# Stick-breaking attention with five weight buffers and logits issued four segments ahead

## What was changed

Two more E buffers are put into the second raw weight tile, so segments cycle through five. Until the attention ends all raw tiles of its weights but the first four use the first raw tile, each load waiting for the split of the tile before. Logits are issued for `at + 4`; VectorE, ScalarE and GpSimd follow one segment further ahead. The first three key pages of the next pair move one or two slots earlier (23, 24, 26 to 22, 23, 24), the fourth from 27 to 26. The two raw loads of the pair after move later in SyncE's order, and the output product's further tiles are loaded only after the last weight transpose. Reads of E and of the raw tile elsewhere follow by index (not shown).

```diff
-              23: ("page", 1, 0), 24: ("page", 1, 1), 25: ("vtok", 1, 2), 26: ("page", 1, 2), 27: ("page", 1, 3),
+              22: ("page", 1, 0), 23: ("page", 1, 1), 24: ("page", 1, 2), 25: ("vtok", 1, 2), 26: ("page", 1, 3),
...
+        E += [RAW[1][:, 4 * i:4 * i + 4, :].rearrange("p k c -> p (k c)") for i in range(2)]
...
+        def raw_of(m):
+
+            return RAW[0 if TB["c"] + 4 <= m <= TB["c"] + 3 * NPAIR + 1 else m % 2]
...
-                    sp.wait_ge(w_split, 2 * m + 1)
+                    sp.wait_ge(w_split, 2 * m + (3 if m > TB["c"] + 4 else 1))
                     src = w_c[:, hp + NPAIR * j] if hp < NPAIR else w_co[:, j]
-                    sp.dma_start(RAW[m % 2][:], src).then_inc(w_raw[m % 2], 16)
+                    sp.dma_start(raw_of(m)[:], src).then_inc(w_raw[m % 2], 16)
...
                         tile(hp + 1, 2)
-                        tile(hp + 2, 0)
                     key_store(hp, 1)
...
-                        tile(hp + 2, 1)
                         spread_keys(hp + 1, 2)
                     for n in (0, 1):
                         key_pages(hp + 1, n)
                     value_pages(hp, 3)
                     if hp < NPAIR - 1:
+                        tile(hp + 2, 0)
                         spread_keys(hp + 1, 1)
                         for n in (2, 3, 4, 5):
                             key_pages(hp + 1, n)
                         value_pages(hp + 1, 0)
+                        tile(hp + 2, 1)
                         spread_keys(hp + 1, 0)
...
+                    sp.wait_ge(wt_tr, NSEG)
...
-                for at in range(-1, NSEG):
-                    G = at + 1
+                for at in range(-2, NSEG):
+                    G = at + 2
...
+                        nc.gpsimd.tensor_tensor(E[G % 5][:, 0:w], E[G % 5][:, 0:w], L[G % 3][:, 0:w],
                                                 ALU.mult).then_inc(w_ready, 1)
...
-                    if 11 <= s < 19 and hp < NPAIR - 1:
-                        split_part(hp + 1, 2, s - 11)
+                    if 10 <= s < 18 and hp < NPAIR - 1:
+                        split_part(hp + 1, 2, s - 10)
...
-                    if at and at + 1 < NSEG:
-                        decayed(at + 1)
+                    if at + 2 < NSEG:
+                        decayed(at + 2)
...
-                    if at + 3 < NSEG:
-                        softplus(at + 3)
+                    if at == 0:
+                        softplus(3)
+                    if at + 4 < NSEG:
+                        softplus(at + 4)
...
-                    if G >= 3:
-                        dve.wait_ge(wt_tr, G - 2)
+                    if G >= 5:
+                        dve.wait_ge(wt_tr, G - 4)
+                    elif G >= 3:
+                        dve.wait_ge(w_split, 2 * TB["c"] + 11)
...
-                    if at + 3 < NSEG:
-                        logit(at + 3)
-                    if 0 <= at + 2 < NSEG:
-                        if seg_of(at + 2)[1] in "BCF":
-                            dve.wait_ge(s_ready, at + 2)
-                        suffix(at + 2)
+                    if at + 4 < NSEG:
+                        logit(at + 4)
+                    if 0 <= at + 3 < NSEG:
+                        if seg_of(at + 3)[1] in "BCF":
+                            dve.wait_ge(s_ready, at + 3)
+                        suffix(at + 3)
...
-                    if at + 3 < NSEG:
-                        logits(at + 3)
+                    if at == 0:
+                        logits(3)
+                    if at + 4 < NSEG:
+                        logits(at + 4)
```

More of the change, by code:

```diff
@@ L725, in split_part @@
                         pool.wait_ge(d_mm, 3 * n0 + unit_of(0, "q", 2) + 5 if m == n0 + 2 else 3 * m + 1)
-                    nc.gpsimd.tensor_tensor(WH[s][:, k, :], RAW[s][:, k, :], zero[:].to_broadcast([P, 1, P]),
+                    nc.gpsimd.tensor_tensor(WH[s][:, k, :], raw_of(m)[:, k, :], zero[:].to_broadcast([P, 1, P]),
                                             ALU.add).then_inc(w_part, 1)
                     pool.wait_ge(w_part, 8 * (3 * hp + j - 2) + part + 1)
-                    rest = nc.gpsimd.tensor_tensor(WL[s][:, k, :], RAW[s][:, k, :], WH[s][:, k, :].bitcast(F32),
+                    rest = nc.gpsimd.tensor_tensor(WL[s][:, k, :], raw_of(m)[:, k, :], WH[s][:, k, :].bitcast(F32),
                                                    ALU.subtract)
@@ L740, in place_queries @@
                         pool.wait_ge(z_mm, seg_at(hp - 1, "C", 1, 0) + 1)
-                        pool.wait_ge(w_ready, seg_at(hp - 1, "C", 1, 0) + 1)
+                        pool.wait_ge(w_ready, PER_PAIR * (hp - 1) + 24 + 3)
                     for h in range(2):
@@ L760, in attention_pool @@
                         pool.wait_ge(decay, G + 1)
-                        nc.gpsimd.tensor_tensor(E[G % 3][:, 0:w], E[G % 3][:, 0:w], L[G % 3][:, 0:w],
+                        nc.gpsimd.tensor_tensor(E[G % 5][:, 0:w], E[G % 5][:, 0:w], L[G % 3][:, 0:w],
                                                 ALU.mult).then_inc(w_ready, 1)
@@ L1001, in softplus @@
                     w = keys_of(seg_of(G)[1], seg_of(G)[3])[1]
-                    e, l = E[G % 3][:, 0:w], L[G % 3][:, 0:w]
+                    e, l = E[G % 5][:, 0:w], L[G % 3][:, 0:w]
                     act.wait_ge(zc, G + 1)
@@ L1480, in logit @@
                     w = keys_of(kind, i)[1]
-                    e, z = E[G % 3][:, 0:w], banks[G % 2][:, 0:w]
+                    e, z = E[G % 5][:, 0:w], banks[G % 2][:, 0:w]
                     dve.wait_ge(z_mm, G + 1)
-                    if G >= 3:
-                        dve.wait_ge(wt_tr, G - 2)
+                    if G >= 5:
+                        dve.wait_ge(wt_tr, G - 4)
+                    elif G >= 3:
+                        dve.wait_ge(w_split, 2 * TB["c"] + 11)
                     if kind == "A":
@@ L1518, in attention_dve @@
                     pages_turned(0, n)
-                for at in range(-3, NSEG + 2):
-                    if at == -2:
+                for at in range(-4, NSEG + 2):
+                    if at == -3:
                         pages_turned(0, 2)
@@ L1960, in turn_weights @@
                     for x in range(w // P):
-                        last = t.transpose(banks[2 + G % 2][:, P * x:P * x + P], E[G % 3][:, P * x:P * x + P], ident[:])
+                        last = t.transpose(banks[2 + G % 2][:, P * x:P * x + P], E[G % 5][:, P * x:P * x + P], ident[:])
                     last.then_inc(wt_tr, 1)
```

## The computation

```python
def stick_breaking(q, k, v, bias, q_pos, k_pos):
    z = jnp.einsum('nqhd,nkhd->nhqk', q, k) * (C_HEAD_DIM ** -0.5) + bias[None, :, None, None]
    mask = (k_pos[None, :] < q_pos[:, None])[None, None]
    log_beta = jax.nn.log_sigmoid(z)
    log_1m = jnp.where(mask, jax.nn.log_sigmoid(-z), 0.0)
    rest = lax.cumsum(log_1m, axis=3, reverse=True) - log_1m
    w = jnp.where(mask, jnp.exp(log_beta + rest), 0.0)
    return jnp.einsum('nhqk,nkhd->nqhd', w, v)
```

## Where the time went without the edit

| what | us |
|---|---|
| median of 3 runs (lowest to highest) | 3134.83 (3134.53 to 3136.26) |
| profiled execution, its time | 3135.41 |
| its span | 3133.6 |
| TensorE busy in the span | 2958.9 (94%) |
| VectorE / ScalarE / GpSimd busy | 1597.0 / 970.5 / 1265.8 |
| TensorE busy in 1880 to 2010 us (middle of the attention) | 123.77 of 130 |
| TensorE / VectorE busy in 2140 to 2160 us (last pair) | 15.36 / 17.38 of 20 |
| granted TensorE clock in 1880 to 2010, 2160 to 2180 | 1.00, 0.74 |

### One profiled run, no edit

One profiled execution on the slowest core, in us unless ns is written; L12 is line 12 of the kernel. 1 busy time (PEld: TensorE's weight loads), 2 busy tenths in 40 slices (PEclk: granted clock), 3 DMA queues, 4 the chain that ended last, 5 costly groups with the idle time before them and its releaser, 6 DMA issues.

```text
span 3133.6 us, 53248 instructions
## 1 busy us (share of the span) xinstructions
PE 2958.9 (94%) x20056; PEld 2783.1 (89%) x20056; DVE 1597.0 (51%) x2291; ACT 970.5 (31%) x1952; POOL 1265.8 (40%) x1028
## 2 busy tenths in 40 slices
PE   6999999999999999997999999997989999999996
PEld 6999988899999999986787788775979999999995
DVE  3565667833322212375777777777682232321236
ACT  2324331211001001025777777777031101100102
POOL 4222222133333333315667667765313333333330
PEclk8999998999999999998999999998999999999998
DMA  3111110233434434313454454443111111111111
GB/s 100 41 42 35 41 40 29 88 128 127 148 127 145 136 129 146 107 54 102 117 143 127 131 144 130 121 133 102 34 34 41 47 47 47 47 40 47 47 40 56
DMA packets 380996, 269.47 MB, mean 86 GB/s; under 512 B 12452, under 2 KB 376689, under 8 KB 378804
## 3 DMA queue, kind: packets, MB, share of 16 engines
q1 hardware_dynamic: 371764, 263.03, 27.8%
q10 hardware_dynamic: 9088, 4.52, 0.5%
HBM read 243.71 MB, written 82.51 MB: 104 GB/s over the span
## 4 chain that ended last, share of the span: by engine, by line
PE 81%; DVE 8%; ACT 4%; issue 2%; POOL 2%; DMA 1%; SPq 1%; DVEq 0%; ACTq 0%; POOLq 0%
PE bank L1725 61%; PE bank L1887 6%; PE bank L1961 2%; PE bank L1902 2%; PE bank L1981 2%; POOL E L761 1%; PE bank L1748 1%; PE bank L1951 1%; PE bank L2093 1%; DVE E L1490 1%; DVE R L1612 1%; ACT L L1014 1%; DVE L L1500 1%; ACT E L1004 1%; PE bank L1939 1%
## 5 line engine op out<-in xcount | busy, mean ns | idle before, releaser
L693 POOL TENSOR_TENSOR WH<-RAW,zero 128x1024 fp32r<-128x1024 f32 (+1 forms) x170 | 318.2, 1872 | 1464.4 <-PE bank L1725 1384.4
L1725 PE MATMUL bank<-XH,WH 128*128 128x352 f32 x2688 | 879.9, 327 | 18.5 <-DVE XL L1625 7.1
L1725 PE MATMUL bank<-XH,WL 128*128 128x352 f32 x2688 | 867.6, 323 | 0.0
L1725 PE MATMUL bank<-XL,WH 128*128 128x352 f32 x2688 | 867.5, 323 | 0.0
L1725 PEld LDWEIGHTS bank<-XH,WH 128*128 128x128 f32 x2688 | 509.3, 189 | 23.7 <-issue 19.5
L1725 PEld LDWEIGHTS bank<-XH,WL 128*128 128x128 f32 x2688 | 510.4, 190 | 0.5
L1725 PEld LDWEIGHTS bank<-XL,WH 128*128 128x128 f32 x2688 | 508.7, 189 | 0.0
L1725 PE MATMUL bank<-HH,WH 128*128 128x352 f32 x1344 | 437.5, 326 | 9.5 <-POOL WL L696 6.3
L1664 DVE TENSOR_TENSOR HF<-SG,bank 128x352 f32<-128x352 f32 x132 | 68.6, 521 | 721.9 <-PE bank L1725 713.6
L1725 PE MATMUL bank<-HH,WL 128*128 128x352 f32 x1344 | 435.0, 324 | 0.0
L1725 PE MATMUL bank<-HL,WH 128*128 128x352 f32 x1344 | 434.8, 324 | 0.0
(11 more groups left out here) (279 smaller groups left out, 4430.0 us busy)
## 6 DMA issues: line engine op xcount, KB each, us to landing
k_by_sample<-in_cache_k_dram SPq DMA_DIRECT2D x64, 512.0 KB, 4.8
v_by_sample<-in_cache_v_dram SPq DMA_DIRECT2D x64, 512.0 KB, 5.8
PK<-k_by_sample SPq DMA_DIRECT2D x128, 256.0 KB, 3.1
PV<-v_by_sample SPq DMA_DIRECT2D x128, 256.0 KB, 4.2
RAW<-in_ffn_w_gate_dram SPq DMA_DIRECT2D x44, 512.0 KB, 3.7
RAW<-in_ffn_w_up_dram SPq DMA_DIRECT2D x44, 512.0 KB, 3.7
RAW<-in_ffn_w_down_dram SPq DMA_DIRECT2D x32, 512.0 KB, 3.9
RAW<-in_ab_w_in_dram SPq DMA_DIRECT2D x24, 512.0 KB, 3.7
```

Of the source, the lines that this page charges most:

```text
L693: nc.gpsimd.tensor_tensor(WH[slot][:, 0:kb, :], RAW[slot][:, 0:kb, :], zero[:].to_broadcast([P, kb, P]), ALU.add).then_inc(w_split, 1)
L1725: last = t.matmul(to[:, 0:CW], w[slot][:, k, :], x[:, k, CH[c]], start=n == 0, stop=n == 3 * kb - 1)
```

## Expected

TensorE was taken to bound most of the attention, and the chain from transpose back to transpose the last pair. From 3135 us, minus 16 for depth, plus 24 for the page wait, gave 3143 us, between 3118 and 3163.

## On the chip

New time over old: 1.0222, so slower.

The changed kernel takes 3203.24 us, the median of 4 runs (3201.62 to 3206.78), against 3135.55 us before. The ratio is 1.0222, with a 95% interval of 1.021 to 1.0234: slower by 67.7 us.

The account below looks back on a forecast made before the run.

Parts of the forecast that it names:

- The wait itself: Slot 24 of each pair: TensorE stands an estimated 4.7 us until the third key page, issued behind the spreading, lands.
- The way to the other side: Strongest counter-case: VectorE stacks earlier relative to TensorE, page wait falls to 1 us a pair, 20 us of waits vanish: 3122 us.
- I take 3.5 us as lost in each of seven pairs, as some waits vanish behind it: Slot 24's wait for the third key page, counted below its estimated 4.7 us: 24 us lost in all.
- I add nothing for it: Spreading of the last key part, behind a raw tile and wanted one step earlier: no cost counted.
- The deeper queue covers that: The raw tile's later loads delay GpSimd's splits, but the deeper segment queue was to hide this: no cost counted.
- About 16 us of it as gained: Attention: extra depth removes about 16 us of TensorE's 26.1 us wait for GpSimd's weights.
- The later loads for the output product: After the attention: these loads fall behind TensorE's first products there, with no cost counted.

## Review

### Why the prediction was right in its cause and wrong in its size

The kernel was forecast slower at 3143 us, between 3118 and 3163; it took 3203.24 us, a loss of 67.7 us where 8 were forecast. **The main cause is the one that was forecast: the third key page of the next pair, moved to slot 24, is loaded behind the spreading of the second key part, so that TensorE stands 5.0 us in each pair.** With that one load issued ahead of the spreading the changed kernel took 3158.88 us, 44.4 of the 67.7 us less; with the new slots alone, in a kernel otherwise as before, it took 47.4 us more.

What failed are the sizes of four terms of the sum: 24 us for the page wait measured 44.4; nothing for the next spreading measured 12.5; nothing for the later raw loads measured 13.3; and of the 16 us that the depth was to gain about 2.5 are left, by an estimate below.

**The wait itself: right.** It was put at 4.7 us, from the end of the stacking, the issues of the spreading and 3.1 us for a page; the trace has 5.00, and 4.9 to 5.1 in all seven pairs. The way to the other side, that VectorE stacks earlier relative to TensorE and the wait falls to 1 us, came true only by 0.7 us in the pairs read: the stacking ended 0.76 us before TensorE came to slot 24 (1953.05 and 1953.81), and 0.04 us before it with the new slots alone (1933.15 and 1933.19), where the waits are 5.5 to 5.9 us.

**"I take 3.5 us as lost in each of seven pairs, as some waits vanish behind it": the largest error of size.** The term was 24 us and measured 44.4, or 6.3 us a pair. Little vanished: with the load moved, TensorE's waits for spread keys and for weights were 14.4 and 18.2 us, against 13.3 and 17.4 behind the gaps. Instead each gap drew more behind it. In six of the seven pairs the moved load saved 27 us of idle time and 11 us of busy time, since behind the gap the matmuls run at half the clock (windows of the changed kernel around one gap: from and to, length, busy us and instructions of TensorE, its weight loads, VectorE, ScalarE and GpSimd, then the granted clock, the DMA share and GB/s):

```profile
1953.80:1958.80 5.00, 0.01 (x1) 0.02 (x1) 2.80 (x5) 2.05 (x6) 4.55 (x10) 0.87 0.66 176
1959.00:1962.00 3.00, 3.00 (x12) 2.98 (x12) 0.69 (x1) 0.00 (x0) 0.52 (x2) 0.50 0.27 80
1963.00:1966.00 3.00, 3.00 (x24) 2.71 (x24) 0.68 (x2) 1.58 (x5) 0.88 (x3) 0.79 0.00 0
1966.00:1969.00 3.00, 3.00 (x53) 2.61 (x52) 0.68 (x2) 1.58 (x5) 0.81 (x2) 1.00 0.02 5
```

After 5 us without a matmul the granted clock is 0.50, which is 1.2 of 2.4 GHz; it rises within the third window (0.79 is the mean of that stretch) and is 1.00 in the fourth. Behind each of the other six gaps, too, 3 us of matmuls stand at 0.50. The Trainium skill, page "TensorE: Matmul & The Clock Gate", section "Part 1: The HAM clock gate", says that the half rate is the default and that activity lifts it; the 0.50 behind this gap agrees.

**"I add nothing for it": a second term left out.** The spreading of the last key part is wanted one step earlier and comes late; TensorE waited 13.3 us for it. With the page load moved, stacking that part one step earlier changed nothing (3158.6 us), because the spreading then ran beside a raw tile issued just ahead of it. With the spreading put ahead of that tile as well the kernel took 3146.1 us, 12.5 us less. The raw tile ahead is not the cause by itself: with two raw tiles, loaded long before, and the stacking late, TensorE still waited 12.5 us. What makes the wait there is the earlier need.

**"The deeper queue covers that" (the later raw loads, at no cost): half right.** The single raw tile holds GpSimd up for some 5 us a pair. In a kernel otherwise as before it cost 37.7 us. At five buffers the depth takes up part of that, not all: two raw tiles at the same depth, with the page load moved, gave 3145.56 us instead of 3158.88, so 13.3 us were left.

**"About 16 us of it as gained", of TensorE's wait for weights: too much.** That wait fell from 26.1 to 17.4 us, by 8.7; the raw loads stood in the way of more, since with two raw tiles it fell to 4.0. The last pair, which has no raw load to wait for but the output product's, did gain: from its predecessor's last transpose of sample output to its own it took 78.6 us before (2110.63 to 2189.19) and 73.6 after (2184.79 to 2258.35). But a step of TensorE now needs its keys earlier: even with two raw tiles its logits waited 14.3 us for turned pages (0.9 before) and 12.5 for spread keys (none before), and its transposes of sample output 4.8 for the copies of turned tokens (none before).

The later loads for the output product cost nothing, as forecast: from the last transpose of sample output to the end it is 944 us in both kernels.

The three costs are 44.4 us for the page's place, 12.5 for the spreading and 13.3 for the raw tile, the last two each measured with the page load moved. Together they are 70.2 us against 67.7 lost, so by this estimate the depth gained about 2.5 us. It rests on the costs adding up, which was not measured: a kernel with all three repaired, by the same estimate 3145.56 - 12.5 = 3133 us and so the time of the kernel before, was not run, and whether the depth gains anything at all stays open.

### What to carry to other kernels

Going one step deeper moves the deadline of everything that step consumes, not only of the buffers that are multiplied: list each load, copy and stacked part with the step that now wants it, and check its place in the in-order queue that issues it. A load behind an issue that waits for another engine is as late as that engine. A gap on a busy TensorE is to be priced above its length (here 6.3 us for 5.0), because the matmuls behind it ran at half the clock. And a buffer taken from a double-buffered tile brings back the load that it hid (here some 5 us of GpSimd's time per pair).

### What was not expected of the hardware

After a gap of 5.0 us the granted clock stood at 0.50 over 1959 to 1962 us, and of the windows shown only that from 1966 us has 1.00 throughout. Small copies within on-chip memory landed later right behind large loads that SyncE had issued: four copies of 88 KB landed 1.7 us after their last issue with a 512 KB load issued 4.6 us ahead, and 3.5 us after it with that load 1.6 us ahead.
